# Letting other streams run between dependent operations, and S5 tables shared with ScalarE, in a two-layer hybrid decoder step

### What is the reference?

```python
def trunk(x, p, pos, ab_state, cd_state, prm):
    h = x
    for i in range(DEPTH):                      # DEPTH = 2, D_MODEL = 1024
        hn = rmsnorm(h, prm['norm_mix'][i])
        if i % 2 == 0:
            out, *st = ab_mixer(hn, pos, ...)   # mLSTM (4 heads) || retention (4 heads)
        else:
            out, *st = cd_mixer(hn, ...)        # HGRN2 (4 heads) || S5 + GLU
        h = h + out
        hn = rmsnorm(h, prm['norm_ff'][i])
        h = h + jnp.matmul(jnp.square(jax.nn.relu(jnp.matmul(hn, prm['w_ff1'][i]))), prm['w_ff2'][i])
        gate = jax.nn.sigmoid(jnp.matmul(rmsnorm(h, prm['norm_ple'][i]), prm['w_ple_gate'][i]))
        h = h + gate * jnp.matmul(p[i], prm['w_ple_proj'][i])
    y = rmsnorm(h, prm['norm_final'])
...
# in cd_mixer, the S5 branch (32 channel groups of 16, 64 complex states each):
    y, xr, xi = s5_scan(u, A_re, A_im, log_dt, B_re, B_im, C_re, C_im, x0_re, x0_im)
    y = y + D_skip * su
    a = jax.nn.gelu(y)
    s = a * jax.nn.sigmoid(jnp.matmul(a, w_glu) + b_glu)
```

### What does the change do?

On VectorE, ScalarE and GpSimd a self wait now counts only what its own stream has done, and a `yield` ahead of it lets another stream go on. The turns are written anew for all engines, and the early copies of the dense weights (`pc`) become a stream k of their own. The two changes of order of S5 write in a row and read with a stride. On the S5 tables GpSimd's copies, scalings and the diagonal go to ScalarE, and a sign is folded into `cG`. The residual `h` has two buffers, as in the kernel before.

```diff
-LANES = "DMQHefbc"
+LANES = "DMQHefbck"
 ORDER = {
...
     "pool":
-        "3f3eD687M14c5H34b8Q16f5Q2f36Q9e5Qe2Qe3Q4e4Q2e2Q2e2Q2e4Q2eQ2e3Q11f2Q66D81f24e66D183e532D",
+        "3f2eke7kD687M14c5H34b20Q8f3Q2f45Q9e7Qe4Qe4Q4e4Q2e4Q2e4Q9f2e5Q2e6Q2eQ2f3Q66D81f24e66D183e532D",
 }
...
     if kind == "pc":
-        return "f"
+        return "k"
...
+class Turn:
+
+    def __init__(self, count):
+        self.count, self.last, self.lane, self.base, self.first = count, {}, None, -1, None
+
+    def begin(self, x):
+        if self.first is None:
+            self.first = self.count.n
+        self.lane, self.base = x, self.count.n
+
+    def end(self):
+        if self.count.n > self.base:
+            self.last[self.lane] = self.count.n
+
+    def own(self):
+        if self.lane is None or self.count.n > self.base:
+            return self.count.n
+        return self.last.get(self.lane, self.first)
...
             def own():
-                act.wait_ge(*A.own())
+                n = turn.own()
+                if n > 0:
+                    act.wait_ge(A.sem, n)
...
-                act.copy(uaT[:, c, 0:n].rearrange("p (r n) -> p n r", r=8), bankM("su", b, c)[:, 0:n].rearrange("p (n r) -> p n r", r=8)).then_inc(*A.up())
+                act.copy(uaT[:, c, 0:n].rearrange("p (r n) -> p r n", r=8), bankM("su", b, c)[:, 0:n].rearrange("p (n r) -> p r n", r=8)).then_inc(*A.up())
...
+            def qb(i):
+                act.wait_ge(*at("W32", i))
+                s = staged("ca", i)
+                act.copy(s, W32).then_inc(*A.up())
+                mark(A, "ca", i)
+                for key, made, src in (("X1", "D32", D32), ("X2", "X2f", m1)):
+                    yield
+                    act.wait_ge(*at(made, i))
+                    s = staged(key, i)
+                    for k in range(4):
+                        act.activation(s[:, 128 * k:128 * k + 128], src[:, 128 * k:128 * k + 128], AF.Copy, scale=rho8[:, 4 * i + k:4 * i + k + 1]).then_inc(*A.up())
+                    mark(A, "stage", key, i)
+                for k in range(4):
+                    act.activation(m2[:, 128 * k:128 * k + 128], ident[:], AF.Copy, scale=pv("s5d", 4 * i + k)).then_inc(*A.up())
+                mark(A, "diag", i)
...
             for x in turns("act"):
+                turn.begin(x)
                 next(lane[x])
+                turn.end()
...
-                ott(mix[:, 4 + oc, 0:n].rearrange("p (n r) -> p r n", r=8), q.rearrange("p (r n) -> p r n", r=8),
-                    uaT[:, oc, 0:n].rearrange("p (r n) -> p r n", r=8), ALU.mult)
+                yield
+                own()
+                tt(mix[:, 4 + oc, 0:n].rearrange("p (n r) -> p n r", r=8), q.rearrange("p (r n) -> p n r", r=8),
+                   uaT[:, oc, 0:n].rearrange("p (r n) -> p n r", r=8), ALU.mult)
...
                 tt(t, bankD("f2", b, L, hf_, c)[:, 0:n], rsD[:, 0:n], ALU.mult)
                 mark(V, "free", "D", "f2", b, L, hf_, c)
-                ott(hc, hc, t, ALU.add)
+                yield
+                own()
+                tt(hc, hc, t, ALU.add)
...
             def qb(i):
...
-                s = stage_buf("ca", i)
-                own()
-                pool.tensor_copy(s, W32).then_inc(*G.up())
-                mark(G, "ca", i)
...
-                s = stage_buf("X1", i)
-                own()
-                tt(r8(s), r8(D32), r8b, ALU.mult)
-                mark(G, "stage", "X1", i)
...
-                s = stage_buf("X2", i)
-                own()
-                tt(r8(s), r8(m1), r8b, ALU.mult)
-                mark(G, "stage", "X2", i)
```

More of the change, by code:

```diff
@@ L1268, in f1 @@
                     yield
-                    rstd(b, L, "f")
+                    yield from rstd(b, L, "f")
             def pl(b, L, c):
@@ L1273, in pl @@
                 if c == 0:
-                    rstd(b, L, "p")
+                    yield from rstd(b, L, "p")
                 yield
@@ L1320, in run @@
                 elif kind == "mr":
-                    mr(*a)
+                    yield from mr(*a)
                 elif kind == "gt1":
-                    gt1(*a)
+                    yield from gt1(*a)
                 elif kind == "gt2":
@@ L1342, in run @@
                 elif kind == "en1":
-                    en1(*a)
+                    yield from en1(*a)
                 elif kind == "en2":
@@ L1368, in run @@
                 elif kind == "nf":
-                    rstd(a[0], 1, "y")
+                    yield from rstd(a[0], 1, "y")
                 elif kind == "qp":
@@ L1375, in run @@
                     yield from qr(*a)
+                elif kind == "qb":
+                    yield from qb(*a)
                 elif kind == "qc":
@@ L1392, in dve_program @@
             live = {}
+            turn = Turn(V)
             def own():
-                dve.wait_ge(*V.own())
+                n = turn.own()
+                if n > 0:
+                    dve.wait_ge(V.sem, n)
             def tt(out, a, b, op):
@@ L1451, in qp @@
                     dve.wait_ge(*at("th_cos"))
-                    wrap(t6, th, 0.0)
+                    dve.tensor_scalar(t6, th, 0.0, I2P, ALU.add, ALU.mult).then_inc(*V.up())
+                    yield
+                    own()
+                    dve.tensor_scalar(t6, t6, RC, None, ALU.add).then_inc(*V.up())
+                    yield
+                    own()
+                    dve.tensor_scalar(t6, t6, -RC, None, ALU.add).then_inc(*V.up())
+                    yield
+                    own()
+                    dve.scalar_tensor_tensor(t6, t6, -2 * PI, th, ALU.mult, ALU.add).then_inc(*V.up())
+                    yield
+                    own()
+                    dve.tensor_scalar(t6, t6, -PI - 0.0 + 4e-6, PI - 0.0 - 4e-6, ALU.max, ALU.min).then_inc(*V.up())
                     mark(V, "th_s")
@@ L1458, in qp @@
                     tt(t5, t5, t7, ALU.mult)
+                    yield
                     own()
                     dve.tensor_scalar(t4, t4, -1.0, None, ALU.add).then_inc(*V.up())
-                    ott(t6, are, are, ALU.mult)
-                    ott(t7, aim, aim, ALU.mult)
-                    ott(t6, t6, t7, ALU.add)
+                    yield
+                    own()
+                    tt(t6, are, are, ALU.mult)
+                    yield
+                    own()
+                    tt(t7, aim, aim, ALU.mult)
+                    yield
+                    own()
+                    tt(t6, t6, t7, ALU.add)
+                    yield
                     own()
                     dve.reciprocal(t6, t6).then_inc(*V.up())
[L1466 to L1473, removed]
+                    yield
+                    own()
+                    tt(zr, t4, are, ALU.mult)
+                    yield
+                    own()
+                    tt(t7, t5, aim, ALU.mult)
+                    yield
+                    own()
+                    tt(zr, zr, t7, ALU.add)
+                    yield
+                    own()
+                    tt(zi, t5, are, ALU.mult)
+                    yield
+                    own()
+                    tt(t7, t4, aim, ALU.mult)
+                    yield
+                    own()
+                    tt(zi, zi, t7, ALU.subtract)
+                    yield
+                    own()
+                    tt(zr, zr, t6, ALU.mult)
+                    yield
+                    own()
+                    tt(zi, zi, t6, ALU.mult)
+                    yield
                     own()
@@ L1478, in qp @@
                     dve.tensor_scalar(t7, th, 8.0, None, ALU.mult).then_inc(*V.up())
+                    yield
                     own()
-                    wrap(thw, t7, 0.0)
+                    dve.tensor_scalar(thw, t7, 0.0, I2P, ALU.add, ALU.mult).then_inc(*V.up())
+                    yield
+                    own()
+                    dve.tensor_scalar(thw, thw, RC, None, ALU.add).then_inc(*V.up())
+                    yield
+                    own()
+                    dve.tensor_scalar(thw, thw, -RC, None, ALU.add).then_inc(*V.up())
+                    yield
+                    own()
+                    dve.scalar_tensor_tensor(thw, thw, -2 * PI, t7, ALU.mult, ALU.add).then_inc(*V.up())
+                    yield
+                    own()
+                    dve.tensor_scalar(thw, thw, -PI - 0.0 + 4e-6, PI - 0.0 - 4e-6, ALU.max, ALU.min).then_inc(*V.up())
                 else:
                     k = i - 3
+                    yield
                     own()
@@ L1491, in qp @@
                         dve.wait_ge(*at("turn_sin", k - 1))
-                    wrap(t6, t7, 0.5 * PI)
+                    dve.tensor_scalar(t6, t7, 0.5 * PI, I2P, ALU.add, ALU.mult).then_inc(*V.up())
+                    yield
+                    own()
+                    dve.tensor_scalar(t6, t6, RC, None, ALU.add).then_inc(*V.up())
+                    yield
+                    own()
```

(145 more changed lines are left out.)

194 lines of the change are left out of this document (143 added, 51 removed).

### Where does the old version spend its time?

How to read it: one execution, slowest core, us unless ns; L and a number is a source line. 1 busy time by engine, 2 the same in 40 slices (tenths; PEclk the granted TensorE clock), 3 DMA queues, 4 the chain that set the end, 5 groups by cost and what they waited for, 6 DMA issues and landing times.

```text
span 2408.1 us, 38385 instructions; the slowest of 8 cores (2361.9 to 2408.1 us)
## 1 busy us (share of the span) xinstructions
PE 1957.3 (81%) x11356; PEld 1030.7 (43%) x11356; DVE 1533.0 (64%) x3139; ACT 990.4 (41%) x1767; POOL 229.2 (10%) x253
## 2 busy tenths in 40 slices
PE   2633689777999699969997999799799977889877
PEld 0311334333344344434443444355444436655455
DVE  4883677873445756773658676745777765565854
ACT  3321432334422453346344534645342473462433
POOL 2011746540000000000000000000000000000000
PEclk9766899898788899989999999899899998999989
DMA  9997334859447899964663343575266667767675
GB/s 189 217 148 154 102 108 131 183 113 237 162 166 179 232 201 217 239 189 139 216 217 109 135 164 132 187 243 209 97 227 224 240 197 241 248 204 235 233 239 189
DMA packets 130628, 451.07 MB, mean 187 GB/s; under 512 B 50432, under 2 KB 70016, under 8 KB 83584
## 3 DMA queue, kind: packets, MB, share of 16 engines
q1 hardware_dynamic: 118224, 385.72, 47.4%
q0 software_dynamic: 12208, 62.90, 17.8%
HBM read 426.02 MB, written 90.70 MB: 215 GB/s over the span
## 4 chain that ended last, share of the span: by engine, by line
PE 52%; DVE 20%; DMA 13%; issue 9%; ACT 4%; SPq 2%; DVEq 1%; ACTq 0%; POOLq 0%
PE pd L552 20%; PE pd L816 15%; PE pm L619 5%; PE pm L552 4%; DVE FR L1398 3%; DMA wb<-wD 2%; DMA wM<-wb 2%; DMA h<-xT 2%; DMA wD<-wf 2%; DMA wD<-wb 1%; DVE FR L1585 1%; PE pn L564 1%; DVE hnM L1504 1%; DVE tD L1398 1%; SPq L2227 1%
## 5 line engine op out<-in xcount | busy, mean ns | idle before, releaser
L552 PE MATMUL pd<-hnD,wD 128*128 128x512 bf16 (+2 forms) x3040 | 614.7, 357 | 33.0 <-ACT rr L1259 12.6
L816 PE MATMUL pd<-hid,wD 128*128 128x512 bf16 (+2 forms) x2560 | 516.2, 358 | 13.2 <-DMA wD<-wb 6.0
L552 PEld LDWEIGHTS pd<-hnD,wD 128*128 128x128 bf16 x3040 | 297.9, 100 | 309.8 <-issue 98.9
L816 PEld LDWEIGHTS pd<-hid,wD 128*128 128x128 bf16 x2560 | 253.7, 100 | 242.7 <-issue 63.3
L1259 ACT ACTIVATE rr<-pd 128x512 bf16<-128x512 f32 (+2 forms) x320 | 167.3, 531 | 263.9 <-PE pd L552 212.1
L552 PE MATMUL pm<-hnM,wM 128*128 128x512 bf16 (+2 forms) x1120 | 232.6, 363 | 36.9 <-DVE hnM L1504 14.5
L619 PE MATMUL pm<-wM,hnM 128*128 128x512 bf16 x816 | 199.7, 395 | 71.2 <-DMA wM<-wf 48.7
L1398 DVE TENSOR_TENSOR tD<-pd,rsD 128x512 f32<-128x512 f32 (+2 forms) x240 | 146.3, 612 | 139.0 <-PE pd L816 109.8
L1242 ACT ACTIVATE sqD<-h 128x512 bf16<-128x512 f32 (+2 forms) x200 | 113.4, 569 | 272.1 <-DVE h L1402 156.4
L1398 DVE TENSOR_TENSOR hid<-rr 128x512 bf16<-128x512 bf16 (+2 forms) x160 | 67.6, 423 | 175.9 <-ACT rr L1259 175.7
L552 PEld LDWEIGHTS pm<-hnM,wM 128*128 128x128 bf16 x1120 | 111.5, 101 | 148.8 <-issue 62.4
(11 more groups left out here) (311 smaller groups left out, 2581.9 us busy)
## 6 DMA issues: line engine op xcount, KB each, us to landing
wD<-wb SPq DMA_DIRECT2D x168, 1024.0 KB, 6.0
wM<-wb SPq DMA_DIRECT2D x82, 1024.0 KB, 7.3
wD<-wf POOLq DMA_DIRECT2D x32, 1024.0 KB, 14.6
wb<-wD SPq DMA_DIRECT2D x32, 1024.0 KB, 13.0
wM<-wf POOLq DMA_DIRECT2D x13, 1024.0 KB, 26.5
wb<-wM SPq DMA_DIRECT2D x13, 1024.0 KB, 32.1
wb<-wf POOLq DMA_DIRECT2D x8, 1024.0 KB, 47.8
FR<-xT SPq DMA_DIRECT2D x6, 1024.0 KB, 18.2
```

The source lines that it names most:

```text
L552: mm = pe.matmul(ps[0:m, 0:n], w[:, k, o:o + m], src[:, k, so:so + n], start=(k == 0), stop=(k == nk - 1))
L816: mm = pe.matmul(ps[:, 0:n], w[:, k, :], hid[:, k, 0:n], start=(k == 0), stop=(k == 15))
```

### What were the times without the change?

| | us |
|---|---|
| median of 3 runs | 2431.1 (2419.73 to 2463.65) |
| the profiled execution: its time | 2409.67 |
| its span (slowest core, core 3) | 2408.1 |
| spans of the eight cores | 2361.9 to 2408.1 |
| TensorE matmuls, busy | 1957.3 (81%) |
| VectorE, busy | 1533.0 (64%) |
| ScalarE, busy | 990.4 (41%) |
| GpSimd, busy | 229.2 (10%) |
| granted TensorE clock, mean of the core | 0.909 |

### What was expected?

TensorE was taken to bound the long middle, with at most some 450 us idle to win. S5 writes 12, tables 8 and self waits 20 us made 40 off 2431: 2391 us, between 2345 and 2435.

### Did it help?

The kernel now needs 4.3% less time.

The changed kernel takes 2299.73 us (median of 4 runs, 2297.68 to 2305.69), the kernel before, run beside it, 2425.41 us. The ratio is 0.957, with a 95% interval of 0.946 to 0.968: faster by 4.3%. In some executions of any of these kernels the cores of one die run at a lower granted clock and the time is some per cent longer; ratios, and from here on medians, leave such executions out (of the four of the kernel before, 2463.65 and 2431.10 us), which is why 0.957 is not the quotient of the two medians above. In a second series both ran on one other chip: 2299.25 against 2397.1 us, ratio 0.958, interval 0.954 to 0.962.

What follows compares the result with a forecast made beforehand.

Steps and rivals of the forecast that it cites:

- within 2%: Whole kernel: time changes by at most 2% either way, chance 0.54; faster by over 2% had 0.40, slower 0.06.
- One wait alone costs little: Dependent operations: a single self wait is cheap, but the chains ending a mixer hold TensorE 60.4 us at g's last scaling.
- 20 us for the self waits: Dependent operations no longer hold up other streams: a third of TensorE's 60.4 us wait at g's last scaling, 20 us.
- The S5 writes in a row: Product into mix and copy into uaT: about 700 ns each, saving some 21 us VectorE, 23 ScalarE; 12 on the path.
- Both engines have slack: VectorE and ScalarE at the S5 changes of order: both have spare time, so only 12 us count on the path.
- The tables: S5 table steps: about 45 us leave GpSimd for thirteen short ScalarE operations; TensorE waits only 7.1 us there, 8 counted.
- The early copies and the clock: Slower way: early copies delay first weight loads by another 27 us each, or TensorE's clock drops below 0.91; about 2455 us.
- The other half of that way: TensorE is granted a lower clock than 0.91 when its gaps close; named with the early copies for about 2455 us.

Runs made afterwards that it cites:

- full waits: The changed kernel, same instruction order, but each self wait counts all streams' work on the engine instead of its own stream's: 2346.71 us, ratio 0.980 to the kernel before.

### Why was the prediction wrong?

The main cause of the measured 4.3% is that VectorE no longer stands still until its last operation has ended before it starts one that needs the result: an operation of another stream goes between, and the wait counts only the stream's own work. With the opened self waits closed again on three engines the kernel took 2377.0 us instead of 2299.3, so they carry 78 of 98 us, and 72 us (3.0% of 2397) are lost with VectorE's alone closed. With the same order of operations, but with a wait that counts all streams instead of one, it took 2346.7 us: 47 us hang on the narrower wait alone.

- **The direction was right, the size was less than half.** 40 us off were forecast, to 2391 us, with 2345 as the lower bound; 2299.7 were measured, 98 us off. The likeliest class was "within 2%". The miss of 91 us has a second part: the sum started from 2431 us, the median of the first three runs, where the kernel before took 2397 in both later series. So 58 us of it are the size of the gain and 34 the starting point.
- **The failed step: "One wait alone costs little", and 20 us for the self waits.** The sum took the one large wait that TensorE showed at the end of a mixer (60.4 us, at the last scaling of g) and gave a third of it to the change. A self wait does cost little, a gap of about 0.1 us; but the trace of before had 1125 such gaps on VectorE, some 118 us, on an engine that holds 20% of the chain; in the changed kernel there were 775, and it held 12%. The table of waits does not name them. Nor is a gap the whole price: where nothing is waited for, the next operation starts 0.08 us before the last one ends, so that a full self wait costs 0.20 us. The term that stood at 20 us was worth 78, by the kernel with the self waits closed again. What ought to have been counted is dependent pairs of VectorE, not named waits of TensorE.
- **The wait it was read from did fall, but not through this.** It went from 60.4 to 27.3 us, more than the third that was counted. With the self waits closed it was 29.6 us, with full waits 28.2, with the strided S5 writes back 27.3 and with the tables back on GpSimd 24.4. None of these brings it back, which leaves the new order of turns; that was not tried alone.
- **The S5 writes in a row: the mechanism right, the share on the path too small.** 12 us were counted on the path, out of 44 us of work for the full blocks. With the strided writes put back alone the kernel took 2328.4 us, 29 us more, for 53 us of work with the shorter blocks. "Both engines have slack" holds for their mean busy shares, 64% and 41%, but more than half of this work was on the path. Of the 44 us 38 came: VectorE's piece fell only to 1041 ns where about 700 was forecast, and ScalarE's 585 made good a part of that.
- **The tables: right.** 8 us were counted, and with them back on GpSimd the kernel took 2308.6 us, 9 more. The work that left GpSimd was less than the 45 us named: its busy time fell by 39 us.
- **The early copies and the clock: one loss came, and was outweighed.** The prediction's way to a slower kernel was that the early copies of the dense weights push back the first loads of wM from wf, by 27 us each. The fourth of these loads went out at 146.8 us instead of 71.0, TensorE's wait for wM grew from 48.7 to 88.2 us, and the first mixer ended 26 us later on core 5. The second phase made 57 us good, and it made 44 good with the self waits closed too. The path can be followed in the trace: the eight early copies were all issued by 12.5 us (from 71.6 to 151.3 before), the first write-back of wM landed at 146.3 us instead of 70.5, and the load followed 0.5 us after it. Every kernel with the new turns shows the long wait (85 to 91 us on the cores looked at), so closing the self waits or moving the tables has no part in it; the copies were not put back alone.
- **The clock went the other way.** The other half of that way was a lower clock once the gaps close; the mean granted clock rose on every core, from 0.906 to 0.922 before to 0.927 to 0.936 after. On core 5 the matmuls took 1925.0 us before and 1895.1 after, for the same 11356 matmuls. So of core 5's 93.8 us, 30 came out of the matmuls themselves, and 64 out of the time between them. The sum had no term for that.

The single reversals add up to 78 + 29 + 9 = 116 us, more than the 98 measured. They may overlap, and the slower first mixer stands against them. With the self waits closed, the new turns, tables and writes together gained 0.8%, some 20 us, though the latter two are worth 38 us by themselves: by that reckoning, which was not run, the new order without the openings would be some 19 us slower than the old one.

### What carries over to other kernels?

Where several streams share an in-order engine, count its dependent pairs before judging a self wait by the table of waits: hundreds of 0.1 us gaps stay unnamed there, and on an engine that held a fifth of the chain most of their sum showed in the time (349 fewer, 70 us by the trace, 47 us of the kernel's). Putting another stream's operation between a dependent pair is a part of the remedy, 31 of 78 us here; the wait must also count only the operation that is needed, or it waits for the filler instead. When a large change moves several things, look at the chain's share by engine rather than at its busy share: VectorE's busy time fell by 4%, its share of the chain from 20% to 12%.

### What did the runs show of the hardware?

- **VectorE's operations overlap when nothing holds the next one.** Pieces of 0.69 us followed each other at 0.61 us; a wait for the piece just ahead made it 0.81. The Trainium skill ("VectorE: DVE Perf Modes", section "The DRAIN you can't avoid") says that the next operation does not start until the pipe is empty, and adds that one that is not held starts earlier; the starts at 0.61 us agree with the addition. The same section of the Trainium skill has a semaphore after each of a chain of copies cost nothing extra. Here every operation updates its semaphore in both kernels and only the waits differ, and there the measurement decides: with the same operations in the same order, the wider wait cost 47 us.
- **A stride costs on the write, not on the read from PSUM.** ScalarE's 512-column eviction took 2590 ns writing bf16 with a stride of 128 bytes and reading in a row, and 585 ns writing in a row and reading fp32 with a stride of 32 bytes, as long as a plain eviction (596 ns). On VectorE 2433 ns, writing with a stride of 16 bytes, became 1041, reading both inputs from SBUF with a stride of 128 bytes, where a plain product takes 489. The Trainium skill ("SBUF — State Buffer", section "Door 1: The DMA port swizzle", note on SBUF cachelines) has a penalty for each access that crosses to a new line of 16 bytes, and 8-byte lines in PSUM. The writes and VectorE's reads from SBUF agree with that; ScalarE's reads from PSUM paid nothing that can be seen.
- **Fewer pauses of TensorE gave back clock as well.** The trace's record of the granted clock on core 5 has 39 stretches at half speed (1.2 of 2.4 GHz), 372 us in all, before the change, and 25 stretches, 296 us, after it; the longest after it, 88.7 us from 77 us on, lies in the wait for wM. On core 3 of the changed kernel TensorE was busy 19.93 us between 60 and 180 us, and its mean clock there was 0.57.
- **The clock can also be low in a busy stretch.** In the profile of before, on core 3, TensorE was busy 169.49 of 170 us at a mean of 0.83; its record shows 162 us at 0.81 there. Core 5 had no such stretch, which is why the comparisons above use it. That stretch of before on core 3, in the table by stretch (length, TensorE busy and matmuls, clock, DMA share, GB/s):

```profile
620.00:790.00 170.00, 169.49 (x834) 0.83 0.59 176
```
